# Two of the seven block products of a pair: 512 moving columns side by side against one high weight block

## The diff under test

In UP5 and UP3 the high weight block is multiplied once by 512 columns, the 256 high activations and the 256 low ones beside them, into a whole PSUM bank; the low weight block is multiplied by the high activations into the bank's first half as before. For that the high and low activations stand in one tensor with the two parts of a contraction block next to each other. VectorE now adds both halves of the bank to the copied partial sum, in two instructions where there was one, for each half of the up result. Their places in VectorE's order and one place in ScalarE's order are new.

```diff
--- before.py
+++ after.py
@@ -155,7 +155,8 @@
             return -(-nc.sbuf_base // 32) * 32
 
         h = sb("h_resid", [P, KD, T])
-        x_hi, x_lo = sb("x_hi", [P, KD, T], F32R), sb("x_lo", [P, KD, T], F32R)
+        x_parts = sb("x_parts", [P, 2, KD, T], F32R)
+        x_hi, x_lo = x_parts[:, 0, :, :], x_parts[:, 1, :, :]
         a_hi, a_lo = sb("a_hi", [P, BLK, T], F32R), sb("a_lo", [P, BLK, T], F32R)
         f = sb("f_out", [P, KD, T])
         raw = sb("w_raw", [P, RING, SLOT])
@@ -315,6 +316,7 @@
         s_seen = sem("partial_sum_copied")
         s_g1, s_sg1, s_sg2 = sem("first_gate_summed"), sem("first_gate_activated"), sem("second_gate_activated")
         s_up1, s_up2 = sem("first_up_summed"), sem("second_up_summed")
+        s_up1hi, s_up2hi = sem("first_up_high_summed"), sem("second_up_high_summed")
 
         HALVES = slice(0, T // 2), slice(T // 2, T)
 
@@ -374,8 +376,15 @@
             i = FORM_OF[product]
             if i < 3:
                 return raw_forms[part][:, i, :, :]
-            at = (i - 3) * KD // 4
-            return (x_hi, x_lo)[part][:, at:at + KD // 4, :].rearrange("p a (b n) -> p (a b) n", b=2)
+            return sum_forms_of(i - 3)[:, :, part, :]
+
+        def sum_forms_of(i):
+            flat = x_parts[:, :, :, :].rearrange("p s a n -> p (s a n)")
+            return flat[:, i * 2 * KD // 2 * T // 2:(i + 1) * 2 * KD // 2 * T // 2].rearrange(
+                "p (k s n) -> p k s n", k=KD // 2, s=2)
+
+        def both_parts(product):
+            return sum_forms_of(FORM_OF[product] - 3)
 
         block = ctx.enter_context(nc.Block())
 
@@ -860,6 +869,14 @@
                     for k in range(KD // 2):
                         at = slice(k * P, (k + 1) * P)
                         w = unit(w_hi, pair, product)[:, at], unit(w_lo, pair, product)[:, at]
+                        if product in (UP5, UP3):
+                            whole = bank[Z_BANKS[pair % 2]].rearrange("p (s n) -> p s n", s=2)
+                            nc.tensor.matmul(whole, w[0], both_parts(product)[:, k, :, :],
+                                             start=(product == UP5 and k == 0), stop=(k == KD // 2 - 1),
+                                             skip_group_check=True)
+                            last = nc.tensor.matmul(out, w[1], form(0, product)[:, k, :], start=False,
+                                                    stop=(k == KD // 2 - 1), skip_group_check=True)
+                            continue
                         x = form(0, product)[:, k, :], form(1, product)[:, k, :]
                         passes = (w[0], x[0]), (w[0], x[1]), (w[1], x[0])
                         for j, (left, right) in enumerate(passes):
@@ -1340,9 +1357,9 @@
                             act.wait_ge(s_up, multiplied(pair - 1, UP7))
                         else:
                             act.wait_ge(s_mm, n0)
-                        units_hi(ahead, 1)
                         if i == 0:
                             seen_of(pair, UP6, 1)
+                        units_hi(ahead, 1)
                         units_hi(ahead, 2)
                     else:
                         down_hi(n0 + 1, 1, pair - 1, UP7)
@@ -1789,13 +1806,23 @@
                 def first_up(pair):
                     dve.wait_ge(s_up, multiplied(pair, UP3))
                     nc.vector.tensor_tensor(U[:, pair % 2, HALVES[0]], bank[Z_BANKS[pair % 2]][:, 0:T // 2],
-                                            seen[1][pair % 2], ALU.add).then_inc(s_up1, 1)
+                                            seen[1][pair % 2], ALU.add).then_inc(s_up1hi, 1)
+
+                def first_up_lo(pair):
+                    dve.wait_ge(s_up1hi, pair + 1)
+                    to = U[:, pair % 2, HALVES[0]]
+                    nc.vector.tensor_tensor(to, bank[Z_BANKS[pair % 2]][:, T // 2:T], to, ALU.add).then_inc(s_up1, 1)
 
                 def second_up(pair):
                     dve.wait_ge(s_seen, 3 * pair + 3)
                     dve.wait_ge(s_up, multiplied(pair, UP5))
                     nc.vector.tensor_tensor(U[:, pair % 2, HALVES[1]], bank[Z_BANKS[pair % 2]][:, 0:T // 2],
-                                            seen[2][pair % 2], ALU.add).then_inc(s_up2, 1)
+                                            seen[2][pair % 2], ALU.add).then_inc(s_up2hi, 1)
+
+                def second_up_lo(pair):
+                    dve.wait_ge(s_up2hi, pair + 1)
+                    to = U[:, pair % 2, HALVES[1]]
+                    nc.vector.tensor_tensor(to, bank[Z_BANKS[pair % 2]][:, T // 2:T], to, ALU.add).then_inc(s_up2, 1)
 
                 def product(pair):
                     dve.wait_ge(s_sg1, pair + 1)
@@ -1820,16 +1847,20 @@
                     more_pairs = i < FAST - 1
                     if more_pairs:
                         units_lo(ahead, 0)
+                    else:
+                        down_lo(n0, 0)
+                    if i:
+                        second_up_lo(pair - 1)
+                    if more_pairs:
                         unit_sums(ahead)
                         units_lo(ahead, 1)
-                    else:
-                        down_lo(n0, 0)
                     first_gate(pair)
                     if i:
                         first_up(pair - 1)
                     if more_pairs:
                         units_lo(ahead, 2)
                     if i:
+                        first_up_lo(pair - 1)
                         product(pair - 1)
                     if more_pairs:
                         units_lo(ahead, 3)
@@ -1838,7 +1869,9 @@
                     if i:
                         a_lo_of(i - 1)
                     second_up(pair)
+                second_up_lo(pair)
                 first_up(pair)
+                first_up_lo(pair)
                 product(pair)
                 a_lo_of(FAST - 1)
                 down_lo(n0 + 2, 2)
```

## The computation

```python
def swiglu(h, w_in, w_out):
    gu = h @ w_in
    gate, up = gu[..., :D_FF], gu[..., D_FF:]      # D_FF = 2816 = 22 chunks of 128
    return (jax.nn.silu(gate) * up) @ w_out
# each of the 4 blocks: h = h + 0.5 * rms_norm(swiglu(rms_norm(h, g_pre), w_in, w_out), g_post)
```

## Where the time went without the edit

| | |
|---|---|
| time, median of 3 runs (lowest to highest) | 1764.96 us (1763.54 to 1765.1) |
| the profiled execution's own time, its span | 1765.51 us, 1763.7 us |
| TensorE matmul busy | 1751.2 us, 99% |
| VectorE, ScalarE busy | 1330.7 us, 75%; 832.4 us, 47% |
| 140 to 150 us, inside a group of 8 pairs: TensorE, VectorE, ScalarE busy | 10.00, 9.08, 5.85 us |
| mean granted TensorE clock | 0.995 of full speed |

### One profiled run, no edit

How to read it: one execution, slowest core, us unless ns; L and a number is a source line. 1 busy time by engine, 2 the same in 40 slices (tenths; PEclk the granted TensorE clock), 3 DMA queues, 4 the chain that set the end, 5 groups by cost and what they waited for, 6 DMA issues and landing times.

```text
span 1763.7 us, 31054 instructions
## 1 busy us (share of the span) xinstructions
PE 1751.2 (99%) x12753; PEld 1571.5 (89%) x12753; DVE 1330.7 (75%) x1918; ACT 832.4 (47%) x1389; POOL 31.2 (2%) x63
## 2 busy tenths in 40 slices
PE   9999999999999999999999999999999999999999
PEld 7899899887588899899988998999887988998998
DVE  6899488589758897497588974966887788974964
ACT  5446255355835455255354552553424554552652
POOL 0000000032000000000000000000000000000000
PEclk9999999999999999999999999999998999999999
DMA  6333223322032333223223332332454223322331
GB/s 203 108 131 109 96 98 115 123 67 81 2 108 69 115 116 108 96 99 118 96 72 119 109 107 96 108 119 85 123 167 126 97 75 116 119 97 96 110 107 49
DMA packets 74438, 183.22 MB, mean 104 GB/s; under 512 B 23712, under 2 KB 30512, under 8 KB 74304
## 3 DMA queue, kind: packets, MB, share of 16 engines
q1 hardware_dynamic: 72128, 179.02, 30.7%
q0 software_dynamic: 1600, 1.52, 0.3%
q10 hardware_dynamic: 576, 0.79, 0.1%
HBM read 174.35 MB, written 6.29 MB: 102 GB/s over the span
## 4 chain that ended last, share of the span: by engine, by line
PE 97%; DVE 1%; DMA 1%; issue 0%; ACT 0%; SPq 0%; ACTq 0%; DVEq 0%
PE bank L866 36%; PE bank L525 16%; PE bank L526 16%; PE bank L527 16%; PE bank L618 4%; PE bank L623 2%; PE bank L927 1%; PE bank L959 1%; PE bank L1025 1%; PE bank L903 1%; PE bank L552 1%; PE bank L544 1%; PE bank L942 1%; PE bank L922 0%; PE bank L592 0%
## 5 line engine op out<-in xcount | busy, mean ns | idle before, releaser
L525 PE MATMUL bank<-a_hi,w_hi 128*128 128x512 f32 (+1 forms) x912 | 334.8, 367 | 1.1 <-issue 1.1
L526 PE MATMUL bank<-a_lo,w_hi 128*128 128x512 f32 (+1 forms) x912 | 332.9, 365 | 0.0
L527 PE MATMUL bank<-a_hi,w_lo 128*128 128x512 f32 (+1 forms) x912 | 332.7, 365 | 0.0
L1170 ACT ACTIVATE w_hi<-w_raw 128x1024 fp32r<-128x1024 f32 x192 | 202.7, 1058 | 198.4 <-DVE w_raw L1550 160.1
L866 PE MATMUL bank<-x_hi,w_hi 128*128 128x256 f32 x1024 | 290.1, 283 | 0.0
L866 PE MATMUL bank<-x_lo,w_hi 128*128 128x256 f32 x1024 | 289.7, 283 | 0.0
L866 PE MATMUL bank<-x_hi,w_lo 128*128 128x256 f32 x1024 | 289.6, 283 | 0.0
L1542 DVE TENSOR_TENSOR w_lo<-w_raw,w_hi 128x1024 fp32r<-128x1024 f32 x192 | 234.5, 1222 | 27.3 <-ACT w_hi L1170 26.4
L1530 DVE TENSOR_TENSOR w_lo<-w_raw,w_hi 128x1024 fp32r<-128x1024 f32 x142 | 173.6, 1223 | 90.7 <-ACT w_hi L1119 90.3
L1119 ACT ACTIVATE w_hi<-w_raw 128x1024 fp32r<-128x1024 f32 x142 | 146.6, 1052 | 198.1 <-PE bank L527 185.4
L866 PE MATMUL bank<-raw_forms_hi,w_lo 128*128 128x256 f32 x768 | 215.8, 281 | 0.0
(11 more groups left out here) (245 smaller groups left out, 2919.6 us busy)
## 6 DMA issues: line engine op xcount, KB each, us to landing
w_raw<-stream SPq DMA_DIRECT2D x312, 512.0 KB, 3.2
h_resid<-xT SPq DMA_DIRECT2D x8, 256.0 KB, 6.2
qT<-stream SPq DMA_DIRECT2D x8, 256.0 KB, 6.2
u_scratch<-V SPq DMA_DIRECT2D x8, 256.0 KB, 2.4
a_lo<-u_scratch SPq DMA_DIRECT2D x8, 256.0 KB, 3.0
qT<-z_scratch SPq DMA_DIRECT2D x8, 256.0 KB, 4.4
outT<-h_resid SPq DMA_DIRECT2D x10, 128.0 KB, 1.8
z_scratch<-kT SPq DMA_DIRECT2D x2, 256.0 KB, 4.6
```

The source lines that it names most:

```text
L525: nc.tensor.matmul(out, lw[0], lx[0], start=first, stop=False)
L526: nc.tensor.matmul(out, lw[0], lx[1], start=False, stop=False)
L527: return nc.tensor.matmul(out, lw[1], lx[0], start=False, stop=last)
L1170: nc.scalar.activation(units_to(w_hi, pair, split), units_from(pair, split), ACT.Copy).then_inc(s_uhi, 1)
```

## Timing with the edit

The kernel now needs 0.67% more time.

The kernel takes 1775.53 us (median of six runs, 1774.02 to 1777.37) where the kernel before, in runs beside it, takes 1764.1 us (1762.15 to 1765.1). The ratio is 1.0067, with a 95% interval of 1.0057 to 1.0077: 11.4 us slower. The profiled execution took 1774.79 us, with a span of 1773.0 us and a mean granted clock of 0.998.

What follows compares the result with a forecast made beforehand. TensorE bounds the block products, with VectorE becoming the bound in seven steps per group. Merges free 13.4 us on TensorE; after waits for UP6's copy about 1 us per group remains, 8 us in all: 1757 us, range 1750 to 1767.

Steps and rivals of the forecast that it cites:

- The gain of a merge, 0.026 us: TensorE's block products: one 512-column product at 0.214 us replaces two short ones at 0.24; 13.4 us over 64 pairs.
- the additions cost VectorE about 0.7 us a pair and make it the bound: VectorE, seven steps of a group: two more additions raise its need from 9.22 to 9.92 us, against TensorE's 9.80.
- The prediction's other path: VectorE: additions without overlap cost 0.46 us each, it needs 10.15 us, total 1773 us; slower by over 0.2%: chance 0.16.
- TensorE would wait for UP6's copy: Before UP7, from a group's second or third pair: TensorE waits, keeping about 0.09 us per pair instead of 0.21.
- 0.58 us of reserve: Between UP6's copy ending at 131.08 and UP7 starting at 131.66; loses about 0.22 and 0.2 us.
- the full gain at a group's ends: At the ends of each group: TensorE keeps the whole merge gain, 0.21 us per pair.

## Looking back

### Why the prediction was wrong

**What made the kernel slower.** The forecast was 1757 us, 8 us faster; it came out 11.4 us slower. The main cause is a place in ScalarE's order that the sum never priced. In the first pair of each group the change lets ScalarE wait for the product UP6 and copy it before it writes the next pair's second set of high weight blocks. ScalarE was idle 2.52 us there, the blocks came 1.0 us later, VectorE's low blocks and its gate addition slid with them, and one pair later TensorE stood 1.36 us at UP7, in each of eight groups, 10.9 us in all. With this place alone put back, the changed kernel took 1765.85 us; moved alone in the old kernel, it took that from 1762.67 to 1771.9 us, with eight waits of 1.0 us. So it is worth 8 to 10 us: 8.2 by the run that puts it back (11.4 less 3.2 us), 9.2 by the run that moves it alone, and by the time of the block products in the eight groups of the traces 9.8 where it was put back (652.6 less 642.8 us) and 9.7 where it was moved alone (649.9 less 640.1). The Trainium skill, in the table that opens "TensorE: Matmul & The Clock Gate", calls ScalarE's queue strict FIFO. The trace agrees: the writing of the blocks, whose input VectorE finished at 108.85 us in the changed kernel, began at 110.34 us, when the copy had gone ahead.

**The gain of a merge, 0.026 us, was mis-sized.** The prediction took 0.214 us as the price of 512 columns, from 282 us for the 1,320 matmuls of each of lines 525 to 527. But the line has two shapes. The groups of the kernel before by form show it, and the starts in its timeline the true distance:

```profile
L525 PE MATMUL bank<-a_hi,w_hi 128*128 128x512 f32 x704 | 274.9, 390 | 1.1 <-issue 1.1
...
L525 PE MATMUL bank<-x_hi,w_hi 128*128 128x512 f32 x408 | 160.9, 394 | 0.0
...
L525 PE MATMUL bank<-a_hi,w_hi 128*128 128x256 f32 x208 | 59.9, 288 | 0.0
```

```profile
92.35 0.39 PE L525 MATMUL bank<-a_hi,w_hi 128*128 128x512 f32 x1
...
93.03 0.39 PE L525 MATMUL bank<-a_hi,w_hi 128*128 128x512 f32 x1
```

208 of the 1,320 have only 256 columns and pull the mean down. Three products of 512 columns take 0.68 us, 0.227 each, which would have left 0.013 us a merge, 6.7 us in all. In its new place the product took about 0.235 us, and the merge freed 0.0055 us: with ScalarE's order of before and the additions in, the kernel took 1765.85 us with the merge and 1768.65 us without it. The gain was 2.8 us and not 13.4.

The Trainium skill, "TensorE: Matmul & The Clock Gate", section "Back-to-back issue gap", states the distance of isolated matmuls of N columns at the full clock as N / 2.4 + 2.5 ns; an estimate by it gives 2.5 ns a merge and 1.3 us in all. The runs agree that a merge saves only a few ns, but 5.5 and not 2.5. The same section's 131 ns for 512 columns in a stream with weight loads does not agree with the 227 ns here.

**That the additions cost VectorE about 0.7 us a pair and make it the bound.** They cost it about 0.6 us, and in the steady pairs it did not become the bound. In the changed kernel the blocks of the next pairs follow each other 9.94 us apart, which is TensorE's own pace (seven products in 9.94 us, no wait listed), and VectorE is idle for 0.11 us of it, waiting for UP3: it needs 9.83 us, against 9.22 before. What the additions did cost was mostly at the two ends of a group. Without the merge and without the moved copy, the additions alone made the kernel 6.0 us slower, 5.2 us of it in the eight groups; in the first group UP7 of the second pair started 0.31 us after the matmul ahead of it (121.30 to 121.61 us) and the last UP3 0.47 us (184.42 to 184.89), where 0.12 is usual. These 0.19 and 0.35 us, eight times, are 4.3 us; where the rest of the 5.2 us lies stays open. The prediction's other path, 1773 us because VectorE would need 10.15 us a pair and bound it, lies near the measured 1775.53 us by luck: VectorE needed 9.83 us, and the loss is two stops in a group and not a slower pace.

**That TensorE would wait for UP6's copy.** The prediction gave the copy 0.58 us of reserve ahead of UP7, took 0.22 us off it for the addition ahead of the gate sum and 0.2 us for TensorE's earlier UP7, and had TensorE wait from the second or third pair on, with some gain left in each. The place was right, and so were the 0.22 us: with ScalarE's order put back the gate addition of the second pair came 0.22 us later than in the old kernel, counted from the group's start. But it was one stop of 1.36 us in the second pair, after which the copy came in time: in the third pair it ended at 132.34 us and UP7 started at 132.67. The prediction took the reserve from a later pair. In the second pair of the kernel before the copy ended at 121.46 us and UP7 started at 121.62, and from a copy's end to a UP7 that waits for it are 0.14 us: 0.02 us to spare. And the prediction granted the full gain at a group's ends, where the loss was.

Together, by the time of the block products in the eight groups: 9.8 us for the moved copy and 5.2 us for the additions, less 2.6 us for the merge, 12.4 us. Each of the three is the difference of two kernels in a chain from the old to the changed one, so they add up to the whole by their making; the separate check is the copy moved in the old kernel, 9.7 us. The whole times gave 11.4 us, within their interval of 10.1 to 13.6.

### What to carry to other kernels

Price every line that a diff moves, also the two that only change places: an engine that takes its work in order gives the wait of the moved instruction to all that stands behind it, and the cost may show one stage later on another engine. Before a mean price is taken from a line, look whether the line holds several shapes; the distance between starts in a stretch with one shape is the safer figure. And look for the reserve where it is smallest, which here was the second pair of a group and not the steady middle.

### What the runs showed of the hardware

A product of 512 columns took 0.227 us from start to start where only such products ran. In the block products it took 0.2325 us where it stood with three of its kind (0.93 us for four), and 0.234 to 0.236 us where it alternated with products of 256 columns (2.83 us for eight pairs of the two, less 0.118 to 0.12 us for each product of 256). The granted clock was 1.00 of full speed, the level of 2.4 GHz, in the stretch of 512 columns and in the block products, before and after. One product of 512 columns was thereby hardly cheaper than two of 256 (0.24 us). The cause stays open.
